# The first two inner tiles of a feed-forward stage, cut by token tile

## The chip, the cores and the metric

The kernel runs on one core of a Trainium2 chip. The metric is the device time of one execution in microseconds. Three runs of the kernel before took 2502.68 to 2506.76 us, with a median of 2505.02.

## The reference

Two transformer stacks of two layers each, on 256 tokens of width 1024, in single precision. The first stack has in each layer a feed-forward stage, a token mixer and a second feed-forward stage. These four feed-forward stages are what is changed. Their core:

```python
def _swiglu(h, w_gate, w_up, w_down):
    return (jax.nn.silu(h @ w_gate) * (h @ w_up)) @ w_down

def first_block(x, c, ...):
    cond = jax.nn.silu(c)
    for l in range(DEPTH):
        mod = cond @ w_ada[l] + b_ada[l]
        sh1, sc1, g1, sh2, sc2, g2, sh3, sc3, g3 = jnp.split(...)
        y = _swiglu(_modulate(x, sh1, sc1), ffn1_w_gate[l], ffn1_w_up[l], ffn1_w_down[l])
        x = _post_norm(x, y, g1, FFN_RES, ln_gain[l, 0], ln_bias[l, 0])
        y = _token_mixer(_modulate(x, sh2, sc2), w_in[l], w_out[l])
        x = _post_norm(x, y, g2, 1.0, ln_gain[l, 1], ln_bias[l, 1])
        y = _swiglu(_modulate(x, sh3, sc3), ffn2_w_gate[l], ffn2_w_up[l], ffn2_w_down[l])
        x = _post_norm(x, y, g3, FFN_RES, ln_gain[l, 2], ln_bias[l, 2])
    return x
```

`_modulate` is `x * (1 + scale) + shift`. The inner width is 2816. The second stack (a mixer with attention and pooling, a convolution mixer, and two stages of 16 experts) follows and is not touched.

## The kernel before

The program is written out by hand for each engine: every engine runs its own list in order, and semaphores join them. The 256 tokens are two token tiles of 128 (0 and 1), the width of 1024 is eight slices of 128.

**Where a stage's input comes from.** VectorE normalizes one token tile after the other into `x_tok` (`norm`, lines 1507 to 1550, with a square root on ScalarE, `root`, line 1150). TensorE transposes tile 0 into psum banks 4 and 5 and tile 1 into banks 6 and 7 (`turn_tile`, line 673; `pn_x` says that a tile is there). ScalarE scales all of tile 0 into `uT` (`turn_first`, line 1140), and half of tile 1 (`turn_tiles`, line 1128); VectorE does the other half of tile 1 (line 1472). `uT` holds slices x 256 tokens.

**Products in three passes.** The products of these stages use numbers rounded to a shorter single-precision type ("fp32r" in the trace, here: the rounded type). Each operand is split into a rounded part (`hi`) and the rest (`lo`), and hi x hi, lo x hi and hi x lo are summed in psum. `u_hi` is made by one rounding of four slices on ScalarE (line 1137) and one on VectorE (line 1482), `u_lo` by VectorE (line 1490). The weights are split likewise: `hi` on ScalarE (lines 1177 and 1189), `lo` on VectorE (lines 1558 and 1571). All these tensors lie in `parts`.

**The loop.** The inner width is 22 inner tiles of 128. `gate_up(t)` makes the gate in the first half of a psum bank and the up part in the second, with 2 x 3 x 8 = 48 products of 256 columns (line 706). Then come the SiLU on ScalarE, the hidden values on VectorE, and `down(t)`, 12 products of 512 columns (line 718). TensorE's order in a stage is `gate_up(0)`, `gate_up(1)`, `down(0)`, then `gate_up(t + 1)`, `down(t)` in a loop of five rounds with four tiles each, and the last `down`. Beside it, VectorE multiplies rows of another matrix (line 1434), and SyncE's queue fetches weights as slots come free.

**The start of a stage.** TensorE transposes tile 0, then tile 1, waits until all of `uT` and `u_hi` is there (`turned`), and begins `gate_up(0)`. In the first stage the input is loaded and not normalized; there the products wait for the first rounded weights. In the other three, both tiles come one after the other from the norm.

## Time and profile before

| | |
|---|---|
| Median of three runs | 2505.02 us |
| Lowest and highest | 2502.68, 2506.76 us |
| The profiled execution | 2502.31 us, span 2500.5 us |
| Busy: TensorE products, weight loads | 2046.9 us (82%), 1298.4 us (52%) |
| Busy: VectorE, ScalarE | 1118.8 us (45%), 528.7 us (21%) |
| DMA | mean 303 GB/s |

The profile is one execution; its span is the time from its first to its last instruction. PE is TensorE's products, PEld its weight loads, DVE VectorE, ACT ScalarE, SPq a transfer issued by SyncE. Products overlap in the array, so the time from one start to the next is shorter than the length shown of one. In the timeline a row merges neighbouring instructions of one kind: `x96` are 96 of them, and the time is from the first's start to the last's end. Idle time before a row stands in brackets, with what ended it. A plain product stands in the trace as two instructions, a rounded one and a transpose as one.

### The profile page before, as it was taken

To read this page: it belongs to the slowest core of one execution; us is meant where nothing else is said; L and a number is where in the kernel's file an instruction comes from. 1 tells how busy PE (TensorE), PEld (TensorE's weight loads), DVE (VectorE), ACT (ScalarE), POOL (GpSimd) and SP (SyncE) were. 2 spreads that over 40 slices of the span, in tenths; PEclk is the share of its full clock that TensorE was granted. 3 is DMA by queue.
4 is the path that set the end of the run, shared out by engine and by line. 5 is a ranking of instruction groups with operands and counts; after the bars stand their busy time and mean duration, and the time that the engine had idled before them with its cause. 6 is when DMAs were issued, how large, how long until landed. Compare 5 with 4: busy or idle time off the path is not lost.

```text
span 2500.5 us, 33381 instructions
## 1 busy us (share of the span) xinstructions
PE 2046.9 (82%) x12372; PEld 1298.4 (52%) x12372; DVE 1118.8 (45%) x1724; ACT 528.7 (21%) x860; POOL 65.2 (3%) x96
## 2 busy tenths in 40 slices
PE   6998988998999898999996776666669686777775
PEld 4997455997899444899864221111148331111111
DVE  3887676888778666788533200000022320000002
ACT  3333133333433132433241000000010110000000
POOL 1000000000000000000200000000000000000000
PEclk8999998999999899899997888888889798777777
DMA  9986765888588665887623999999993389999996
GB/s 340 328 301 243 278 228 177 300 289 310 201 315 291 220 228 188 309 318 269 220 93 134 410 410 410 410 410 409 410 331 152 134 343 410 409 410 410 410 410 261
DMA packets 289371, 758.03 MB, mean 303 GB/s; under 512 B 17616, under 2 KB 125424, under 8 KB 289184
## 3 DMA queue, kind: packets, MB, share of 16 engines
q1 hardware_dynamic: 282368, 737.34, 78.5%
q0 software_dynamic: 6688, 19.78, 2.4%
q8 instruction: 36, 0.59, 0.1%
q14 instruction: 23, 0.19, 0.0%
q10 hardware_dynamic: 256, 0.13, 0.0%
HBM read 756.01 MB, written 1.18 MB: 303 GB/s over the span
## 4 chain that ended last, share of the span: by engine, by line
PE 54%; DMA 21%; SPq 13%; DVE 6%; issue 3%; ACT 2%; DVEq 1%; ACTq 0%
PE psum L706 21%; DMA W<-in_w_exp_up 16%; SPq L502 12%; PE psum L718 10%; PE psum L746 5%; PE psum L767 4%; PE psum L1101 3%; PE psum L1040 3%; DMA W_mod<-in_mod_w 2%; DMA W<-in_w_exp_down 1%; PE psum L942 1%; PE psum L679 1%; ACT uT L1147 1%; SPq L506 1%; PE psum L1052 1%
## 5 line engine op out<-in xcount | busy, mean ns | idle before, releaser
L706 PE MATMUL psum<-parts 128*128 128x256 f32 x4224 | 529.5, 286 | 14.9 <-DVE parts L1558 7.6
L706 PEld LDWEIGHTS psum<-parts 128*128 128x128 f32 x4224 | 526.9, 195 | 22.5 <-issue 16.2
L1040 PE MATMUL psum<-W,scr 128*32 128x512 f32 x2048 | 320.2, 728 | 176.0 <-DMA W<-in_w_exp_up 160.9
L1434 DVE SCALAR_TENSOR_TENSOR mod_acc<-W_mod,cond,mod_acc 128x1024 f32<-128x1024 f32 x196 | 251.8, 1285 | 50.7 <-issue 28.2
L1940 DVE TENSOR_TENSOR scr<-scr,psum 128x256 f32<-128x256 f32 x32 | 13.5, 422 | 583.2 <-ACT scr L1384 583.2
L1040 PEld LDWEIGHTS psum<-W,scr 128*32 128x32 f32 x2048 | 51.8, 118 | 416.7 <-DMA W<-in_w_exp_up 335.8
L718 PE MATMUL psum<-parts 128*128 128x512 f32 x1056 | 257.8, 393 | 0.0
L1558 DVE TENSOR_TENSOR parts<-W,parts 128x1024 fp32r<-128x1024 f32 x176 | 207.1, 1220 | 56.8 <-ACT parts L1177 56.8
L1065 PE MATMUL psum<-W,scr 128*32 128x256 f32 x2048 | 175.0, 491 | 60.8 <-DMA W<-in_w_exp_down 43.7
L718 PEld LDWEIGHTS psum<-parts 128*128 128x128 f32 x1056 | 192.6, 188 | 45.3 <-DVE parts L1571 8.2
L1177 ACT ACTIVATE parts<-W 128x1024 fp32r<-128x1024 f32 x176 | 175.7, 1051 | 46.4 <-issue 46.4
L767 PE MATMUL psum<-W,uT 128*128 128x512 f32 x384 | 174.7, 612 | 3.3 <-DVE uT L1478 3.3
L1065 PEld LDWEIGHTS psum<-W,scr 128*32 128x32 f32 x2048 | 69.8, 135 | 161.7 <-DMA W<-in_w_exp_down 88.3
L1077 PE MATMUL psum<-scr 128*128 128x512 f32 x256 | 123.0, 625 | 31.6 <-DVE scr L1953 29.6
L1384 ACT ACTIVATE scr<-psum 128x256 f32<-128x256 f32 x32 | 12.3, 384 | 614.2 <-PE psum L1040 614.2
L1953 DVE COPY scr<-psum 32x256 f32<-32x256 f32 x64 | 27.2, 426 | 243.9 <-PE psum L1065 243.5
L767 PEld LDWEIGHTS psum<-W,uT 128*128 128x128 f32 x384 | 74.3, 197 | 92.4 <-issue 92.3
L1196 ACT ACTIVATE att<-psum 128x256 f32<-128x256 f32 x88 | 33.8, 384 | 380.9 <-PE psum L706 380.9
L1571 DVE TENSOR_TENSOR parts<-W,parts 128x1024 fp32r<-128x1024 f32 x88 | 107.3, 1220 | 10.3 <-ACT parts L1189 10.3
L1189 ACT ACTIVATE parts<-W 128x1024 fp32r<-128x1024 f32 x88 | 92.9, 1056 | 43.7 <-PE psum L718 43.7
L1077 PEld LDWEIGHTS psum<-scr 128*128 128x128 f32 x256 | 47.9, 197 | 96.5 <-issue 48.7
L679 PE MATMUL psum<-k_ident,x_tok 128*128 128x128 f32 x160 | 33.5, 380 | 67.3 <-DVE x_tok L1542 62.7
(283 smaller groups left out, 1694.5 us busy)
## 6 DMA issues: line engine op xcount, KB each, us to landing
W<-in_w_exp_down SPq DMA_DIRECT2D x128, 1024.0 KB
W<-in_w_exp_gate SPq DMA_DIRECT2D x256, 512.0 KB, 14.2
W<-in_w_exp_up SPq DMA_DIRECT2D x256, 512.0 KB, 15.7
W_mod<-in_mod_w SPq DMA_DIRECT2D x123, 1024.0 KB, 5.3
W<-in_ffn_w_gate SPq DMA_DIRECT2D x44, 1024.0 KB, 9.6
W<-in_ffn_w_up SPq DMA_DIRECT2D x44, 1024.0 KB, 12.1
W<-in_ffn_w_down SPq DMA_DIRECT2D x44, 1024.0 KB, 9.3
W<-in_w_in SPq DMA_DIRECT2D x24, 1024.0 KB, 8.6
```

Of the source, the lines that this page charges most:

```text
L502: sp.dma_start(W[:, s, D * n:D * n + D], w[layer, ds(e, 1), P * s:P * s + P, :] .rearrange("a p n -> p (a n)")).then_inc(landed[s], 16)
L706: ins = pe.matmul(psum[:, 4 + t % 2, S * g:S * g + S], w[:, t % 2, g, kc, :], u[:, kc, :], start=(n == 0 and kc == 0), stop=(n == 2 and kc ...
L718: ins = pe.matmul(psum[:, 2 * tt + h, :], h_[:, t % 2, P * tt:P * tt + P], w[:, t % 2, 512 * h:512 * h + 512], start=(t == 0 and n == 0), ...
L746: ins = pe.matmul(psum[:, 2 * tt + h, :], src[:, kc, P * tt:P * tt + P], w[:, kc % 2, 512 * h:512 * h + 512], start=(kc == 0), stop=(kc == ...
L767: ins = pe.matmul(psum[:, bank, :], uT[:, kc, P * t:P * t + P], part(W[:, s, :], 0, 4, 512)[:, kc % 4, :], start=(kc == 0), stop=(kc == KC ...
L1040: ins = pe.matmul(psum[32 * q:32 * q + 32, 4, :].rearrange("p (g n) -> p g n", g=2), xe_now[:, kc, :], w[:, :, q, :], start=(kc == 0), sto ...
L1065: ins = pe.matmul(psum[32 * q:32 * q + 32, 6, 0:256], e_hT[:, c % 2, 32 * (c // 2):32 * (c // 2) + 32], part(W[:, s, :], 0, 2, D)[:, c % 2 ...
L1077: ins = pe.matmul(psum[:, 2 * tt + h, :], GT[:, P * tt:P * tt + P], R[:, 512 * h:512 * h + 512], start=first, stop=True, skip_group_check= ...
L1177: ins = act.activation(gu_hi[:, t % 2, g, :, :], part(W[:, b + g, :], 0, KC, STEP)[:, :, P * (t % 2):P * (t % 2) + P], copy)
L1434: ins = dve.scalar_tensor_tensor(acc[:, :], w, col, acc[:, :], mul, add)
L1558: ins = dve.tensor_tensor(gu_lo[:, t % 2, g, :, :], part(W[:, b + g, :], 0, KC, STEP)[:, :, P * (t % 2):P * (t % 2) + P], gu_hi[:, t % 2, ...
L1571: dve.tensor_tensor(d_lo[:, t % 2, :], part(W[:, b + 2, :], 0, 2, D)[:, t % 2, :], d_hi[:, t % 2, :].bitcast(F32), sub).then_inc(lo_d, 1)
```

## The change

Three things change in the four feed-forward stages, and nothing else.

- TensorE: the first two passes of inner tiles 0 and 1 are cut in two by token tile. `first_tokens(t)` multiplies token tile 0 (128 columns), `other_tokens(t)` token tile 1 and then the third pass for all 256 columns. In the three later stages, `first_tokens(0)` stands ahead of the transposes of token tile 1.
- ScalarE: token tile 0 of `u_hi` is rounded at once in `turn_first`, in all eight slices, with a new semaphore `u_first`. The square root of token tile 1 is put between slices 5 and 6 of tile 0. The later rounding covers token tile 1 alone.
- VectorE: its rounding covers token tile 1 alone, and `u_lo` waits for `u_first`.

```diff
@@ -301,6 +301,7 @@
         lo_gu = sem("gate_up_low")
         lo_d = sem("down_low")
         u_low = sem("uT_low")
+        u_first = sem("uT_high_first_tile")
         pe_gu = sem("pe_gate_up")
         act_silu = sem("act_silu")
         dve_h = sem("dve_hidden")
@@ -693,6 +694,32 @@
 
             def ffn(l, k):
                 f0 = 1 + l * (2 * TILES) + k * TILES
+
+                def products(t, g, n, c0, c1):
+
+                    w, u = ((gu_hi, u_hi), (gu_lo, u_hi), (gu_hi, u_lo))[n]
+                    for kc in range(KC):
+                        ins = pe.matmul(psum[:, 4 + t, S * g + c0:S * g + c1], w[:, t, g, kc, :], u[:, kc, c0:c1],
+                                        start=(g == n == kc == c0 == 0), stop=(g == 1 and n == 2 and kc == KC - 1), skip_group_check=True)
+                    return ins
+
+                def first_tokens(t):
+
+                    pe.wait_ge(lo_gu, f0 + (t + 1))
+                    for g in range(2):
+                        for n in range(2):
+                            products(t, g, n, 0, P)
+
+                def other_tokens(t):
+
+                    for g in range(2):
+                        for n in range(2):
+                            products(t, g, n, P, S)
+                    pe.wait_ge(u_low, l * 2 + (k + 1))
+                    for g in range(2):
+                        ins = products(t, g, 2, 0, S)
+                    ins.then_inc(pe_gu, 1)
+
                 def gate_up(t, i=0):
 
                     pe.wait_ge(lo_gu, f0 + i * 4 + (t + 1))
@@ -700,8 +727,6 @@
                         pe.wait_ge(dve_h, f0 + i * 4 + (t - 1))
                     for g in range(2):
                         for n, (w, u) in enumerate(((gu_hi, u_hi), (gu_lo, u_hi), (gu_hi, u_lo))):
-                            if t == 0 and g == 0 and n == 2:
-                                pe.wait_ge(u_low, l * 2 + (k + 1))
                             for kc in range(KC):
                                 ins = pe.matmul(psum[:, 4 + t % 2, S * g:S * g + S], w[:, t % 2, g, kc, :],
                                                 u[:, kc, :], start=(n == 0 and kc == 0),
@@ -722,8 +747,18 @@
                             ins.then_inc(acc_t0, 1)
                     ins.then_inc(pe_down, 1)
 
-                gate_up(0)
-                gate_up(1)
+                turn = 6 * l + 4 * k + 1
+                turn_tile(turn, 0)
+                if turn == 1:
+                    turn_tile(turn + 1, 1)
+                pe.wait_ge(u_first, 2 * l + k + 1)
+                first_tokens(0)
+                if turn > 1:
+                    turn_tile(turn + 1, 1)
+                first_tokens(1)
+                turned(4 * l + 3 * k)
+                other_tokens(0)
+                other_tokens(1)
                 down(0)
                 with pe.Fori(0, PAIRS) as i:
                     for t in range(1, 5):
@@ -906,14 +941,10 @@
                                     start=True, stop=True)
             ins.then_inc(pe_cols, 1)
             for l in range(LAYERS):
-                turn_tiles(6 * l + 1)
-                turned(l * 4)
                 ffn(l, 0)
                 turn_tiles(6 * l + 3)
                 turned(l * 4 + 1)
                 mixer(l)
-                turn_tiles(6 * l + 5)
-                turned(l * 4 + 3)
                 ffn(l, 1)
 
 
@@ -1134,10 +1165,10 @@
                     ins = act.activation(uT[:, kc, P:S], src, copy, bias=u_shift[:, kc:kc + 1], scale=u_scale[:, kc:kc + 1])
                 if split:
                     act.drain()
-                    ins = act.activation(u_hi[:, 0:4, :], uT[:, 0:4, :], copy)
+                    ins = act.activation(u_hi[:, 0:4, P:S], uT[:, 0:4, P:S], copy)
                 ins.then_inc(tr_act, 1)
 
-            def turn_first(inst, s):
+            def turn_first(inst, s, split=False, between=lambda: None):
 
                 act.wait_ge(cols_ready, s + 1)
                 for kc in range(KC):
@@ -1145,7 +1176,12 @@
                         act.wait_ge(tr_pe, inst * 4 + kc // 4 + 1)
                     src = psum[:, 4 + kc // 4, P * (kc % 4):P * (kc % 4) + P]
                     ins = act.activation(uT[:, kc, 0:P], src, copy, bias=u_shift[:, kc:kc + 1], scale=u_scale[:, kc:kc + 1])
+                    if kc == 5:
+                        between()
                 ins.then_inc(tr_first, 1)
+                if split:
+                    act.drain()
+                    act.activation(u_hi[:, :, 0:P], uT[:, :, 0:P], copy).then_inc(u_first, 1)
 
             def root(s, t):
 
@@ -1155,8 +1191,11 @@
             def norm_turn(s, inst, split=False):
 
                 root(s - 1, 0)
-                turn_first(inst, s)
-                root(s - 1, 1)
+                if split:
+                    turn_first(inst, s, True, lambda: root(s - 1, 1))
+                else:
+                    turn_first(inst, s)
+                    root(s - 1, 1)
                 turn_tiles(inst, s, split)
 
             def weights(l, k, t, i=0):
@@ -1295,7 +1334,7 @@
             act.wait_ge(zeroed, 3)
             for l in range(LAYERS):
                 if l == 0:
-                    turn_first(0, 0)
+                    turn_first(0, 0, True)
                     turn_tiles(0, 0, split=True)
                     for t in range(2):
                         high_gate_up(0, 0, t)
@@ -1477,11 +1516,11 @@
                     src = psum[:, 7, P * (kc % 4):P * (kc % 4) + P]
                     ins = dve.tensor_scalar(uT[:, kc, P:S], src, u_scale[:, kc:kc + 1], u_shift[:, kc:kc + 1], mul, add)
                 if split:
-                    dve.wait_ge(tr_first, 1 + UT_TURNS.index(inst))
                     dve.drain()
-                    ins = dve.tensor_copy(u_hi[:, 4:8, :], uT[:, 4:8, :])
+                    ins = dve.tensor_copy(u_hi[:, 4:8, P:S], uT[:, 4:8, P:S])
                 ins.then_inc(tr_dve, 1)
                 if split:
+                    dve.wait_ge(u_first, 1 + [0, 3, 4, 7].index(inst))
                     dve.drain()
                     for h in (1, 0):
                         if h == 0:
```

**TensorE at the start of layer 0's second feed-forward stage.** `k_ident,x_tok` are the transposes of a token tile, `parts` the rounded operands; a name in brackets is a semaphore. Before:

```order
L679 MATMUL psum<-k_ident,x_tok 128x128 [waits x_tok_tiles]
L679 MATMUL psum<-k_ident,x_tok 128x128 x7
L679 MATMUL psum<-k_ident,x_tok 128x128 [waits x_tok_tiles]
L679 MATMUL psum<-k_ident,x_tok 128x128 x7
L706 MATMUL psum<-parts 128x256 [waits uT_half_dve,gate_up_low,uT_half_act,uT_first_tile]
L706 MATMUL psum<-parts 128x256 x15
L706 MATMUL psum<-parts 128x256 [waits uT_low]
L706 MATMUL psum<-parts 128x256 x31
L706 MATMUL psum<-parts 128x256 [waits gate_up_low]
L706 MATMUL psum<-parts 128x256 x47
L718 MATMUL psum<-parts 128x512 [waits dve_hidden,down_low]
```

After:

```order
L680 MATMUL psum<-k_ident,x_tok 128x128 [waits x_tok_tiles]
L680 MATMUL psum<-k_ident,x_tok 128x128 x7
L702 MATMUL psum<-parts 128x128 [waits gate_up_low,uT_high_first_tile]
L702 MATMUL psum<-parts 128x128 x31
L680 MATMUL psum<-k_ident,x_tok 128x128 [waits x_tok_tiles]
L680 MATMUL psum<-k_ident,x_tok 128x128 x7
L702 MATMUL psum<-parts 128x128 [waits gate_up_low]
L702 MATMUL psum<-parts 128x128 x31
L702 MATMUL psum<-parts 128x128 [waits uT_half_dve,uT_half_act,uT_first_tile]
L702 MATMUL psum<-parts 128x128 x31
L702 MATMUL psum<-parts 128x256 [waits uT_low]
L702 MATMUL psum<-parts 128x256 x15
```

The transposes of tile 1 have moved behind 32 products of 128 columns that wait for `u_first` alone. Another 32 stand between these transposes and the wait for all of `uT` (`uT_half_dve`), and the third pass is behind the narrow ones. In the first stage the transposes of both tiles stand ahead of the first product, as before.

**ScalarE at the same place.** `uT<-psum` is the scaling of one slice, `rstd<-inv` a square root, `parts<-uT` the rounding. Before:

```order
L1153 ACTIVATE rstd<-inv 128x1 [waits norm_variance]
L1147 ACTIVATE uT<-psum,u_shift,u_scale 128x128 [waits turned_banks,scale_plus_one]
L1147 ACTIVATE uT<-psum,u_shift,u_scale 128x128 x3
L1147 ACTIVATE uT<-psum,u_shift,u_scale 128x128 [waits turned_banks]
L1147 ACTIVATE uT<-psum,u_shift,u_scale 128x128 x3
L1153 ACTIVATE rstd<-inv 128x1 [waits norm_variance]
L1134 ACTIVATE uT<-psum,u_shift,u_scale 128x128 [waits turned_banks]
L1134 ACTIVATE uT<-psum,u_shift,u_scale 128x128 x3
L1137 ACTIVATE parts<-uT 128x1024
```

After:

```order
L1189 ACTIVATE rstd<-inv 128x1 [waits norm_variance]
L1178 ACTIVATE uT<-psum,u_shift,u_scale 128x128 [waits turned_banks,scale_plus_one]
L1178 ACTIVATE uT<-psum,u_shift,u_scale 128x128 x3
L1178 ACTIVATE uT<-psum,u_shift,u_scale 128x128 [waits turned_banks]
L1178 ACTIVATE uT<-psum,u_shift,u_scale 128x128
L1189 ACTIVATE rstd<-inv 128x1 [waits norm_variance]
L1178 ACTIVATE uT<-psum,u_shift,u_scale 128x128 x2
L1184 ACTIVATE parts<-uT 128x8x128
L1165 ACTIVATE uT<-psum,u_shift,u_scale 128x128 [waits turned_banks]
L1165 ACTIVATE uT<-psum,u_shift,u_scale 128x128 x3
L1168 ACTIVATE parts<-uT 128x4x128
```

The second square root has moved up by two slices, and there are two roundings, of 1024 and 512 columns, in place of one of 1024.

## Rows read from the trace of the kernel before

**Rows 1.** The page, engines' busy time and TensorE's clock in 40 slices.
```profile
PE 2046.9 (82%) x12372; PEld 1298.4 (52%) x12372; DVE 1118.8 (45%) x1724; ACT 528.7 (21%) x860; POOL 65.2 (3%) x96
PEclk8999998999999899899997888888889798777777
```

**Rows 2.** The page: chain that ended last, by line, and line 706.
```profile
PE psum L706 21%; DMA W<-in_w_exp_up 16%; SPq L502 12%; PE psum L718 10%; PE psum L746 5%; PE psum L767 4%; PE psum L1101 3%; PE psum L1040 3%; DMA W_mod<-in_mod_w 2%; DMA W<-in_w_exp_down 1%; PE psum L942 1%; PE psum L679 1%; ACT uT L1147 1%; SPq L506 1%; PE psum L1052 1%
L706 PE MATMUL psum<-parts 128*128 128x256 f32 x4224 | 529.5, 286 | 14.9 <-DVE parts L1558 7.6
```

**Rows 3.** The first stage's loop; per engine busy us (instructions), clock, DMA, GB/s.
```profile
60.00:230.00 170.00, 170.00 (x1220) 157.84 (x1219) 136.04 (x159) 61.85 (x75) 4.90 (x6) 1.00 0.84 297
```

**Rows 4.** Timeline, start of the first stage; start, length, engine, line.
```profile
36.63 1.06 ACT L1137 ACTIVATE parts<-uT 128x1024 fp32r<-128x1024 f32 x1
...
37.59 3.88 ACT L1177 ACTIVATE parts<-W 128x1024 fp32r<-128x1024 f32 x4
...
42.09 14.09 PEld L706 LDWEIGHTS psum<-parts 128*128 128x128 f32 x96 [7.82 <-issue]
...
56.10 2.60 PEld L718 LDWEIGHTS psum<-parts 128*128 128x128 f32 x12
```

**Rows 5.** Timeline, start of layer 0's second stage.
```profile
412.16 2.90 ACT L1147 ACTIVATE uT<-psum,u_shift,u_scale 128x128 f32<-128x128 f32 x8 [7.28 <-PE psum L679]
...
414.92 0.24 ACT L1153 ACTIVATE rstd<-inv 128x1 f32<-128x1 f32 x1
...
416.30 1.97 PE L679 MATMUL psum<-k_ident,x_tok 128*128 128x128 f32 x8 [3.80 <-DVE x_tok L1542]
417.44 1.51 ACT L1134 ACTIVATE uT<-psum,u_shift,u_scale 128x128 f32<-128x128 f32 x4 [2.29 <-PE psum L679]
419.02 1.06 ACT L1137 ACTIVATE parts<-uT 128x1024 fp32r<-128x1024 f32 x1
...
419.74 0.69 DVE L1482 CAST parts<-uT 128x1024 fp32r<-128x1024 f32 x1
...
420.52 2.36 DVE L1490 TENSOR_TENSOR parts<-uT,parts 128x1024 fp32r<-128x1024 f32 x2
...
420.66 14.23 PEld L706 LDWEIGHTS psum<-parts 128*128 128x128 f32 x96 [2.80 <-issue]
434.81 2.60 PEld L718 LDWEIGHTS psum<-parts 128*128 128x128 f32 x12
```

**Rows 6.** Slices of 1 us in which the clock rose; line 706's PE, PEld, then clock.
```profile
47.00:48.00 1.00, 1.00 (x7) 1.00 (x7) 0.58 1.00 401
...
426.00:427.00 1.00, 1.00 (x7) 1.00 (x7) 0.64 1.10 347
```

**Rows 7.** Timeline of weight loads: loop, transposes, plain products of 64 columns.
```profile
437.46 5.93 PEld L706 LDWEIGHTS psum<-parts 128*128 128x128 f32 x48
443.31 2.60 PEld L718 LDWEIGHTS psum<-parts 128*128 128x128 f32 x12
...
411.40 0.86 PEld L679 LDWEIGHTS psum<-k_ident,x_tok 128*128 128x128 f32 x8 [3.11 <-DVE x_tok L1542]
416.29 1.56 PEld L679 LDWEIGHTS psum<-k_ident,x_tok 128*128 128x128 f32 x8 [4.03 <-DVE x_tok L1542]
...
1294.15 1.86 PEld L992 LDWEIGHTS psum<-scr 128*128 128x128 f32 x16
```

**Rows 8.** Lines 706 and 658: one weight load's ns, least, median, most.
```profile
L706 PEld LDWEIGHTS psum<-parts x4224: 187/192/338, 42.1 to 1195.6; 128*128 128x128 f32 x192
...
L658 PEld LDWEIGHTS psum<-mod_acc,k_ones x224: 106/107/110, 81.8 to 1186.7; 128*32 128x32 f32 x112
```

**Rows 9.** Timeline: one plain product of 128 columns, and the next one.
```profile
894.49 0.39 PE L790 MATMUL psum<-scr,qm 128*128 128x128 f32 x2
894.71 0.60 PE L791 MATMUL psum<-scr,qm 128*128 128x256 f32 x2
```

**Rows 10.** Timeline: line 706's first products in layer 1's second stage.
```profile
1007.61 14.29 PEld L706 LDWEIGHTS psum<-parts 128*128 128x128 f32 x96 [2.80 <-issue]
```

## The prediction

> **What bounds the kernel now.** I read the page's busy shares and clock line first, then its costliest groups, then stretches of the four feed-forward stages, and last the timeline where each of them begins.
>
> The reader is to see that TensorE is the busiest engine, at 82% of the span, and that line 706, the gate and up products that are changed here, alone makes 21% of the chain that ended last [rows 1, 2]. Inside a feed-forward loop TensorE is busy 170.00 us of 170.00 at the full clock, while VectorE has 20% to spare and the DMA engines 16% [rows 3]. So whatever is added to or taken from TensorE's products at the start of such a stage moves the whole rest of the program; nothing behind it takes it back.
>
> Next, how a stage begins. In layer 0's second one, TensorE transposes token tile 1 at 416.30, ScalarE and VectorE scale and round until 420.4, and the 96 products of the first two inner tiles run from 420.66 until the first down product's weights at 434.81 [rows 5]. These 4.4 us between the transposes and the products, and the wait for tile 1 ahead of them, are the gap that the change wants to fill.
>
> **What is done to the number of products.** Before, each of the two inner tiles takes 48 products of 256 columns (2 matrices, 3 passes, 8 slices). After, passes 1 and 2 are cut in token tiles: 64 products of 128 columns and 16 of 256 for each inner tile. That is 160 instead of 96 instructions, with the same columns in sum, and each of the 64 added ones brings a weight load of its own. 64 products of 128 columns stand ahead of the point where all of uT must be ready, and behind that point stand 64 of 128 and 32 of 256 columns: 96 again, as many as before. So the change gains only if a product of 128 columns is cheaper than one of 256. That one price decides.
>
> **The price of one product.** The loop's 48 products take from 437.46 to 443.31, 0.122 us each, of which streaming 256 columns at 2.4 GHz is 0.107 [rows 7]. No rounded product of 128 columns is in the trace, so I bound it. What a weight load costs shows where the columns are few: 16 plain products of 64 columns, which stream in 0.027 to 0.053 us, still load their weights in 1.86 us, (1.86 - 0.19)/15 = 0.111 each [rows 7]. The load of rounded weights lasts a median 192 ns, as the 128-wide plain ones do (0.19), and 32 columns of weights last 107 [rows 8]: 85 ns for 96 more columns, or 0.113 us for 128, whatever the type. So the nearest rows say that a 128-column product waits for its weights and takes 0.11 us, hardly less than the 0.122 of a 256-column one. I take 0.11.
>
> The cheap end: if the load were wholly hidden, half the columns save 0.053 of 0.122 us, 0.069 each. The dear end: a plain product of 128 columns is two instructions and takes 894.71 - 894.49 = 0.22 us [rows 9]; if the rounded type loses its single pass at so few columns, that is its price.
>
> The Trainium skill ("TensorE: Matmul & The Clock Gate", section on LDWEIGHTS) puts a weight load at its columns over 1.2 GHz, an estimate of 0.107 us for 128, which rows 7 and 8 agree with. The same page's section "Back-to-back issue gap" speaks against me: in a stream of pairs it gives 81 ns a product at 128 columns. By that figure (and 0.107 at half clock) the working below would give an estimate of -0.7 us in each later stage and +2.3 in the first, +0.2 in sum instead of +18.6. No run here has a rounded product that narrow.
>
> **The clock.** At the start of a stage the granted clock is half. It rose at 47.8 us in the first stage (0.58 in the slice from 47) and at 426.7 in the second (0.64 from 426), 5.7 and 6.0 us after the products began [rows 6]. At half clock, 128-wide weights take (1.56 - 0.23)/7 = 0.19 us, against (0.86 - 0.14)/7 = 0.10 at full [rows 7]; I take 0.20 for a product of 128 columns there. I let the clock rise as long after the first product as it does now.
>
> **The three later stages (those whose input is a norm).** Times are those of layer 0's second stage.
> - ScalarE scales tile 0 from 412.16 for 2.90 us [rows 5]. The square root of tile 1 (0.24 us, at 414.92) now goes between slices 5 and 6, at the time it had, so tile 1's x_tok is as early as before, or up to 0.35 us earlier where ScalarE was late. Two slices of 0.36 follow, to 415.9, then the rounding of 1024 columns (1.06 as in rows 5): the first products can start at 417.1. ScalarE was idle here until 417.44, so the rounding itself is hidden. If it were not, tile 1's turn would feel it.
> - TensorE: 32 products; 6.0 us at half clock hold 30, two more make 423.3. Only then come the 8 transposes of tile 1, ready since 416.30 and now queued behind the products: 0.86, to 424.2. They are 7 us late, which is the added wait: the second half of uT, on ScalarE and VectorE, is waited for by the 96 products behind. It is made in 1.51 + 0.07 + about 0.6 (half of 1.06 and its start), so by 426.5. Meanwhile the second 32 products run 3.5 us, to 427.7: that wait is covered by 1.2 us. u_lo, 2.4 us on VectorE, is there by 429.0, needed at 431.2. The cover is gone if a product costs less than 0.07 us.
> - Then 64 x 0.11 + 32 x 0.122 = 10.9 us, to 438.6, against 434.8 before. **+3.8 us.** I take it for each of the three; the last of them has the same length of 14.29 us for its 96 loads [rows 10]. Sum +11.4.
>
> **The first stage.** It has no gap to fill: the input is there at the start and the products wait for the rounded weights. ScalarE rounds uT at 36.63 in one piece of 1.06 and the weights from 37.59 [rows 4]; now it rounds 1024 and 512 columns, 0.6 more, so the products start at 42.7 and not 42.1. Then 5.7 us at half clock hold 28 of the 128 narrow products, 100 x 0.11 = 11.0, and 32 x 0.122 = 3.9: 63.3 against 56.1. **+7.2 us.** VectorE's cast gets half as long, which nobody waits for.
>
> **Other edits.** The psum start flag moved to one product, the semaphore and the shifted wait of u_low: nothing, they add no busy instruction. SyncE and GpSimd queues are not reordered; the weights they fetch come free later with TensorE's work, and at 84% DMA share in the loop they catch up.
>
> **Sum.** 7.2 + 11.4 = +18.6 us. The profiled execution took 2502.31 us (span 2500.5); that is 2.7 below the median of 2505.02. Against the median: 2505.0 + 18.6 = **2523.6 us**.
>
> **Rivals.**
> - **The dear product.** Each narrow one costs 0.22 us, 0.43 at half clock. For: it is what a product of 128 columns costs in the only type for which the trace has one, and every rounded product now has 256 columns or more. Against: its weight load is no longer than the plain one's. A later stage: 14 in 6.0 us, 18 x 0.22 to 427.1, transposes 0.9, 32 x 0.22 to 434.9, 64 x 0.22 + 3.9 to 452.9: +18.1. The first: 42.7 + 5.7 + 115 x 0.22 + 3.9 = 77.6: +21.5. In sum +75.8, 2581 us.
> - **The clock stays low.** The narrow products run at half clock throughout. For: during tile 1's transposes, 128 columns wide too, it was low (they took 1.56 and not 0.86, [rows 7]). Against: it is 1.00 throughout the loop. If it rose only behind the narrow products, a later stage would end at 417.1 + 64 x 0.20 + 1.6 + 64 x 0.20 + 32 x 0.21 = 451.0, +16.2, the first at 42.7 + 25.6 + 6.8 = 75.1, +19.0: +68, 2573 us.
> - **Not slower: the weight loads hide.** The mechanism is TensorE loading the next weights within the 0.069 us of a narrow product; it decides below about 0.08. For: the loop's 0.122 is only 0.015 above streaming, so loads do overlap. Against: [rows 7, 8]. A later stage: 32 x 0.107 at half clock to 420.5, transposes 1.6 to 422.1, uT ready 424.4, second products to 424.7, 64 x 0.069 + 3.9 to 433.0: -1.8. The first: 53 products in 5.7 us, 75 x 0.069 + 3.9 to 57.5: +1.4. In sum -4.0, 2501 us. By the 81 ns of the Trainium skill's page, the same mechanism would end at no change.
>
> **Chances.** Forecast 0.53; dear product 0.30; low clock 0.05; hidden loads 0.12, of which 0.07 faster and 0.05 the same. A measurement of this kernel can tell about 0.2%, 5 us, from no change. So faster 0.07, same 0.05, slower 0.88. The range leaves out the hidden loads and holds the rest: 2508 (the forecast with the clock rising some microseconds earlier in each stage) to 2590 (the dear product with 9 us for a lost overlap).
>
> **What would show it.** The distance between narrow products at full clock: 0.11 (forecast), 0.22 (dear), 0.07 (hidden). The first narrow product of layer 0's second stage 0.8 us behind the time at which tile 1's transposes start now; the transposes of tile 1 about 7 us later than now; no idle time ahead of the products behind uT; the granted clock back at 1.00 some 6 us after the first narrow product; the loops unchanged, 5.85 us for 48 products. I am wrong if a narrow product costs less than 0.10 or more than 0.13 us, or if a later loop absorbs the delay.

## The result: 41 us slower, and the profile after

The changed kernel took a median of 2547.82 us (2544.24 to 2553.47, five runs), the kernel before 2506.74 us in the same comparison. The ratio is 1.0171, with a 95% interval of 1.0159 to 1.0184: slower by 41.1 us. The forecast was 18.6 us slower and a range of 2508 to 2590; the direction was right and the size was missed by a factor of 2.2.

The profiled execution of the changed kernel took 2552.04 us, 49.7 more than that of the kernel before. On its page, the first two lines answer to [rows 1], the others show where the products went. Line 702 is the new `products`, line 731 the loop's `gate_up`.

```profile
PE 2087.0 (82%) x12628; PEld 1346.3 (53%) x12628; DVE 1118.0 (44%) x1724; ACT 531.3 (21%) x864; POOL 64.9 (3%) x96
...
PEclk6999898999899899899997988888879888888887
...
L731 PE MATMUL psum<-parts 128*128 128x256 f32 x3840 | 473.2, 283 | 0.0
...
L702 PEld LDWEIGHTS psum<-parts 128*128 128x128 f32 x640 | 103.4, 258 | 21.6 <-ACT parts L1184 12.9
```

The 4 x 160 products now take 103.4 us. The 4 x 96 that they replace took 55.6: 14.09, 14.23 and 14.29 by [rows 4, 5, 10], and 12.97 in layer 1's first stage. That is 48 us more, of which only some stands in what used to be idle time. The busy share of TensorE is 82% as before and tells nothing of this. The rows of the kernel before that are needed for the two later stages, and the first transposes behind the first stage:

```profile
241.03 1.57 PEld L679 LDWEIGHTS psum<-k_ident,x_tok 128*128 128x128 f32 x8 [5.71 <-issue]
...
621.98 1.57 PEld L679 LDWEIGHTS psum<-k_ident,x_tok 128*128 128x128 f32 x8 [7.89 <-issue]
...
631.71 12.97 PEld L706 LDWEIGHTS psum<-parts 128*128 128x128 f32 x96 [2.80 <-issue]
644.61 2.60 PEld L718 LDWEIGHTS psum<-parts 128*128 128x128 f32 x12
...
998.35 0.86 PEld L679 LDWEIGHTS psum<-k_ident,x_tok 128*128 128x128 f32 x8 [3.11 <-DVE x_tok L1542]
...
1021.83 2.60 PEld L718 LDWEIGHTS psum<-parts 128*128 128x128 f32 x12
```

Now the changed kernel. The weight loads show how a stage begins: start, length, engine, line. First the first stage, then layer 0's second (its answers of before are in [rows 5, 7]), then layer 1's first.

```profile
32.51 3.11 PEld L680 LDWEIGHTS psum<-k_ident,x_tok 128*128 128x128 f32 x16 [0.60 <-DVEq L1837]
44.28 30.05 PEld L702 LDWEIGHTS psum<-parts 128*128 128x128 f32 x160 [8.66 <-issue]
74.26 2.60 PEld L743 LDWEIGHTS psum<-parts 128*128 128x128 f32 x12
...
428.89 0.86 PEld L680 LDWEIGHTS psum<-k_ident,x_tok 128*128 128x128 f32 x8 [3.11 <-DVE x_tok L1581]
434.43 6.90 PEld L702 LDWEIGHTS psum<-parts 128*128 128x128 f32 x32 [4.68 <-ACT parts L1184]
441.28 1.57 PEld L680 LDWEIGHTS psum<-k_ident,x_tok 128*128 128x128 f32 x8
442.83 22.09 PEld L702 LDWEIGHTS psum<-parts 128*128 128x128 f32 x128
464.85 2.60 PEld L743 LDWEIGHTS psum<-parts 128*128 128x128 f32 x12
...
657.40 6.90 PEld L702 LDWEIGHTS psum<-parts 128*128 128x128 f32 x32 [3.82 <-ACT parts L1184]
664.25 1.57 PEld L680 LDWEIGHTS psum<-k_ident,x_tok 128*128 128x128 f32 x8
665.80 15.12 PEld L702 LDWEIGHTS psum<-parts 128*128 128x128 f32 x128
```

The reader is to see two things. The 128 products behind tile 1's transposes took 22.09 us in one stage and 15.12 in another, though they are the same instructions with no wait among them. And the 32 ahead of the transposes took 6.90 both times, 0.214 us each, which is the price at half clock. The granted clock explains the difference; of each such row, here and below, the third number from the end is the clock:

```profile
68.00:69.00 1.00, 1.00 (x7) 1.00 (x7) 0.50 0.00 0
69.00:70.00 1.00, 1.00 (x9) 1.00 (x8) 0.74 0.00 0
...
457.00:458.00 1.00, 1.00 (x7) 1.00 (x7) 0.50 0.23 3
458.00:459.00 1.00, 1.00 (x8) 1.00 (x7) 0.68 0.07 16
...
666.00:668.00 2.00, 2.00 (x15) 2.00 (x16) 0.79 0.00 0
...
1052.00:1054.00 2.00, 2.00 (x18) 2.00 (x17) 0.86 1.10 349
```

In the kernel before, the clock rose 5.7 and 6.0 us after the first product in layer 0's two stages [rows 6], and 3.2 and 6.2 us after it in layer 1's (at 634.9 and 1013.8):

```profile
634.00:635.00 1.00, 1.00 (x6) 1.00 (x6) 0.53 0.00 0
...
1013.00:1014.00 1.00, 1.00 (x7) 1.00 (x7) 0.59 1.11 349
```

Now it rose 25.2 us after it in the first stage (at 69.5), 24.2 in the second (458.6), 9.4 in the third (666.8) and 10.1 in the fourth (1052.6). In the first two it came only after the first wide products, the third passes of 256 columns, had begun: 4.7 and 2.1 us after they did (at 64.8 and 456.5).

A small table, from the first weight load of tile 0's transposes to that of the first down product, in us. The last three rows are runs told below.

| | stage 1 | stage 2 | stage 3 | stage 4 | sum of the differences |
|---|---|---|---|---|---|
| before | 25.08 | 23.41 | 22.63 | 23.48 | |
| changed | 41.75 | 35.96 | 28.84 | 29.01 | +41.0 |
| every narrow product streams its columns twice | 32.86 | 27.39 | 27.54 | 27.00 | +20.2 |
| changed, clock up at the start | 29.88 | 24.50 | 24.22 | 24.21 | +8.2 |
| before, clock up at the start | 22.58 | 20.25 | 20.23 | 21.21 | -10.3 |

The stages account for 41.0 of the 49.7 us between the two profiled executions. That the medians differ by about as much, 41.1, is in part luck: which stages get the clock late is not the same in every execution, as the first experiment shows. Nothing behind them took any of it back: from the first down product of the first stage to the next transposes it is 184.94 us (74.26 to 259.20), against 184.93 before. The other 9 us of the profiled execution lie outside the changed stages: 1.5 in the start of the kernel, 1.9 in the two mixers together and 5.3 behind the first stack, and the last of these, whose code no run changes, took between 1478.7 and 1485.6 us in the profiles of all these kernels.

### The profile page after: what moved, and what is told of

Its sections match the earlier page's. It is cut to its first block, busy times and chain, and to the rows that moved or that the text cites. A ratio compares the mean times of both kernels' runs of the same rounds, so it can differ in the third digit from the quotient of the medians.

```text
span 2550.2 us, 33901 instructions
## 1 busy us (share of the span) xinstructions
PE 2087.0 (82%) x12628; PEld 1346.3 (53%) x12628; DVE 1118.0 (44%) x1724; ACT 531.3 (21%) x864; POOL 64.9 (3%) x96
## 4 chain that ended last, share of the span: by engine, by line
PE 55%; DMA 21%; SPq 12%; DVE 5%; issue 3%; ACT 2%; DVEq 1%; ACTq 0%
PE psum L731 18%; DMA W<-in_w_exp_up 16%; SPq L503 11%; PE psum L743 9%; PE psum L781 5%; PE psum L702 4%; PE psum L802 3%; PE psum L1132 3%; PE psum L1071 3%; DMA W_mod<-in_mod_w 3%; SPq L507 1%; DMA W<-in_w_exp_down 1%; PE psum L973 1%; PE psum L680 1%; PE psum L1083 1%
## 5 line engine op out<-in xcount | busy, mean ns | idle before, releaser
L731 PEld LDWEIGHTS psum<-parts 128*128 128x128 f32 x3840 | 471.3, 192 | 6.2
L731 PE MATMUL psum<-parts 128*128 128x256 f32 x3840 | 473.2, 283 | 0.0
L1071 PEld LDWEIGHTS psum<-W,scr 128*32 128x32 f32 x2048 | 53.4, 120 | 401.0 <-DMA W<-in_w_exp_up 314.4
L1096 PE MATMUL psum<-W,scr 128*32 128x256 f32 x2048 | 155.5, 432 | 99.3 <-DMA W<-in_w_exp_down 84.2
L743 PEld LDWEIGHTS psum<-parts 128*128 128x128 f32 x1056 | 192.7, 188 | 45.2 <-DVE parts L1610 8.2
L1216 ACT ACTIVATE parts<-W 128x1024 fp32r<-128x1024 f32 x176 | 175.7, 1051 | 46.4 <-issue 46.4
L1108 PE MATMUL psum<-scr 128*128 128x512 f32 x256 | 137.1, 685 | 31.7 <-DVE scr L1992 29.6
L1096 PEld LDWEIGHTS psum<-W,scr 128*32 128x32 f32 x2048 | 60.2, 120 | 186.7 <-DMA W<-in_w_exp_down 131.4
L702 PE MATMUL psum<-parts 128*128 128x128 f32 (+1 forms) x640 | 104.5, 343 | 20.5 <-ACT parts L1184 12.0
L702 PEld LDWEIGHTS psum<-parts 128*128 128x128 f32 x640 | 103.4, 258 | 21.6 <-ACT parts L1184 12.9
L1610 DVE TENSOR_TENSOR parts<-W,parts 128x1024 fp32r<-128x1024 f32 x88 | 107.3, 1219 | 10.3 <-ACT parts L1228 10.3
L1108 PEld LDWEIGHTS psum<-scr 128*128 128x128 f32 x256 | 53.9, 223 | 104.0 <-issue 56.7
```

Of the source, the lines that this page charges most:

```text
L702: ins = pe.matmul(psum[:, 4 + t, S * g + c0:S * g + c1], w[:, t, g, kc, :], u[:, kc, c0:c1], start=(g == n == kc == c0 == 0), stop=(g == 1 ...
L731: ins = pe.matmul(psum[:, 4 + t % 2, S * g:S * g + S], w[:, t % 2, g, kc, :], u[:, kc, :], start=(n == 0 and kc == 0), stop=(n == 2 and kc ...
L743: ins = pe.matmul(psum[:, 2 * tt + h, :], h_[:, t % 2, P * tt:P * tt + P], w[:, t % 2, 512 * h:512 * h + 512], start=(t == 0 and n == 0), ...
L1071: ins = pe.matmul(psum[32 * q:32 * q + 32, 4, :].rearrange("p (g n) -> p g n", g=2), xe_now[:, kc, :], w[:, :, q, :], start=(kc == 0), sto ...
L1096: ins = pe.matmul(psum[32 * q:32 * q + 32, 6, 0:256], e_hT[:, c % 2, 32 * (c // 2):32 * (c // 2) + 32], part(W[:, s, :], 0, 2, D)[:, c % 2 ...
L1108: ins = pe.matmul(psum[:, 2 * tt + h, :], GT[:, P * tt:P * tt + P], R[:, 512 * h:512 * h + 512], start=first, stop=True, skip_group_check= ...
```

## Experiments

The theory after the result was: the price of a narrow product at full clock is as forecast, but while narrow products run, the clock comes back much later, and a narrow product at half clock costs 0.21 us. The rivals: narrow products are dear at any clock; the transposes and pauses between them keep the clock down; the number of products does.

### One part undone: the first stage whole again

```diff
                 if turn == 1:
                     turn_tile(turn + 1, 1)
-                pe.wait_ge(u_first, 2 * l + k + 1)
-                first_tokens(0)
-                ...
+                    turned(4 * l + 3 * k)
+                    pe.wait_ge(u_first, 1)
+                    pe.wait_ge(u_low, 1)
+                    gate_up(0)
+                    gate_up(1)
+                else:
                 ...
```

> The changed kernel with the first feed-forward stage's two inner tiles multiplied whole again (the three later stages as changed). Clock theory (narrow products cost 0.11 us at full clock, 0.21 at half, and the clock comes back late while they run): the first stage's 96 products take 14.0 us instead of 30.0 for its 160, so 16 us less than the changed kernel, 25 us above the one before. Dear-product theory (a narrow product costs more than a wide one whatever the clock): the same 16 us, so this run only weighs the part; it falls if the gain is below 13 us.

Measured: 2531.05 us, ratio to before 1.0095 (1.0073 to 1.0118), so 25.1 above before and some 16 to 17 below the changed kernel. The first stage took 24.83 us. Two of the three stages left as changed took 29.47 and 28.62, the third 35.74: in this execution it was another stage than in the changed kernel's whose clock came late. So the late clock is no property of one stage. Both theories expected the same time here; the run weighs the first stage and does not choose between them.

### The cut alone, nothing ahead of anything

```diff
                 turn_tile(turn, 0)
-                if turn == 1:
-                    turn_tile(turn + 1, 1)
+                turn_tile(turn + 1, 1)
                 pe.wait_ge(u_first, 2 * l + k + 1)
-                first_tokens(0)
-                if turn > 1:
-                    turn_tile(turn + 1, 1)
-                first_tokens(1)
                 turned(4 * l + 3 * k)
+                first_tokens(0)
+                first_tokens(1)
                 other_tokens(0)
```

> The products cut by token tile as changed, but nothing ahead of anything: both token tiles are transposed and all of uT and u_hi is awaited before the first narrow product. Clock theory: the clock still comes back late, after 9 us at the earliest and behind the first wide products at the latest, in all four stages, so 160 products take 22.6 to 30 us against 14.2: 8 to 16 us more in each stage, 2540 to 2568 us. Rival (the late clock comes from the transposes and pauses between the narrow products): the clock is back 6 us after the first product, 160 products take 6.0 + 11.0 + 3.9 = 21 us in each stage, +7 each, 2535 us, with the granted clock at 1.00 from then on.

Measured: 2574.1 us, ratio 1.027 (1.0247 to 1.0292), 6 us above the upper end that the clock theory gave. All four stages were of the slow kind: 41.13, 38.46, 38.22 and 38.29 us. Layer 0's second, weight loads and then clock:

```profile
436.46 29.62 PEld L702 LDWEIGHTS psum<-parts 128*128 128x128 f32 x160 [2.53 <-issue]
466.02 2.60 PEld L743 LDWEIGHTS psum<-parts 128*128 128x128 f32 x12
...
450.00:452.00 2.00, 2.00 (x11) 2.00 (x11) 0.50 0.12 7
...
460.00:462.00 2.00, 2.00 (x17) 2.00 (x17) 0.81 0.00 0
462.00:464.00 2.00, 2.00 (x20) 2.00 (x20) 1.00 0.01 4
```

160 products without a pause, and the clock is back after 24 us. So the rival that blames transposes and pauses falls; if anything they helped, since with them the clock came early in four of the six later stages seen, and here in none. This is the worst of all kernels, 26 us above the changed one, but only a part of these 26 us is the gap that the changed kernel fills. Where the clock is late in both, in layer 0's second stage, the products ahead of the transposes gain 2.5 us (38.46 against 35.96); in layer 1's two stages the difference of 9.4 and 9.3 is mostly the clock.

### The same products, each streaming its columns twice

```diff
+                        if c1 - c0 == P:
+                            out_, cols_ = part(psum[:, 4 + t, :], S * g, 2, P), u[:, kc, c0:c1].unsqueeze(1).to_broadcast([P, 2, P])
+                        else:
+                            out_, cols_ = psum[:, 4 + t, S * g:S * g + S], u[:, kc, :]
-                        ins = pe.matmul(psum[:, 4 + t, S * g + c0:S * g + c1], w[:, t, g, kc, :], u[:, kc, c0:c1],
+                        ins = pe.matmul(out_, w[:, t, g, kc, :], cols_,
```

> The changed kernel with the same order and number of products, but every product of 128 columns streams its 128 columns twice (256 columns, both halves of the gate or up part of the bank; the second copy goes where the other token tile belongs, so the sums are not the reference's). Clock theory: twice the streaming is faster, as the clock comes back about 6 us after the first product in each stage. Layer 0's second stage: 6.5 + 0.9 + 128 x 0.122 = 23.0 us from first product to first down product instead of 30.4; first stage 6 + 132 x 0.122 = 22.1 instead of 30.0; the other two 23 instead of 23.4. In sum 16 us less than the changed kernel, about 2531 us. Rival (the number of products and the pauses set the clock, not what they stream): the clock rises where it does in the changed kernel, no gain, 1 to 3 us more for 0.122 instead of 0.11.

Measured: 2526.11 us, ratio 1.0081 (1.0055 to 1.0107). Order and number of products are those of the changed kernel, the streamed columns are twice as many in the narrow ones, and it is some 22 us faster, where the clock theory expected 16. Its sums are not those of the reference, as the second copy of the columns goes where the other token tile belongs. In layer 0's second stage:

```profile
422.32 5.69 PEld L706 LDWEIGHTS psum<-parts 128*128 128x128 f32 x32 [4.69 <-ACT parts L1188]
427.95 0.90 PEld L680 LDWEIGHTS psum<-k_ident,x_tok 128*128 128x128 f32 x8
428.82 15.41 PEld L706 LDWEIGHTS psum<-parts 128*128 128x128 f32 x128
444.16 2.60 PEld L747 LDWEIGHTS psum<-parts 128*128 128x128 f32 x12
...
425.00:426.00 1.00, 1.00 (x7) 1.00 (x6) 0.00 (x0) 0.00 (x0) 0.00 (x0) 0.50 1.03 414
426.00:427.00 1.00, 1.00 (x9) 1.00 (x9) 0.00 (x0) 0.00 (x0) 0.00 (x0) 0.78 1.02 406
427.00:428.00 1.00, 1.00 (x11) 1.00 (x10) 0.00 (x0) 0.00 (x0) 0.00 (x0) 1.00 1.03 410
```

The clock rose at 426.4, 4.1 us after the first product (4.4 in the first stage), and the three later stages are alike within 0.6 us. The rival of the number of products falls. It is what a product streams that differs, and the clock that follows.

### The changed kernel with the clock up at the start

TensorE's waits are filled with plain products of 512 columns on constants, into psum banks that are free and are overwritten later. In the first try they were too many:

```diff
+                def fill(n, bank):
+                    for _ in range(n):
+                        pe.matmul(psum[:, bank, :], ident[:, :], K["decay"][:, 0:2, :].rearrange("p a b -> p (a b)"), start=True, stop=True,
+                                  skip_group_check=True)
...
+                if turn == 7:
+                    fill(16, 7)
                 turn_tile(turn, 0)
                 if turn == 1:
                     turn_tile(turn + 1, 1)
+                    pe.wait_ge(tr_first, 1)
+                    fill(8, 4)
+                else:
+                    fill(8, 7)
```

> The changed kernel with plain products of 512 columns on constants, into psum banks that are free, in TensorE's waits ahead of the first narrow product (8 of them in each stage, and 16 more ahead of token tile 0's transposes in layer 1's first stage), so that the clock is up when the narrow products start. Their results are overwritten. Clock theory: narrow products run at 0.11 us throughout; first stage 18 us instead of 30, later stages from tile 0's transposes to the first down product 24.5 us instead of 36, 29 and 29: 8 us above the kernel before, about 2515 us. If narrow products cost more than 0.11 at full clock too, or if they bring the clock down again, it stays near the changed kernel, above 2535 us.

Measured: 2534.67 us, ratio 1.0110 (1.0089 to 1.0131), 20 us above what was expected and just under the 2535 that was named for the other case; the trace has to tell. The clock was at 1.00 in all four stages from the first narrow product on, but I had sized the filling by instructions and not by products, and a plain product is two instructions of 0.43 us. It ran past the wait it was to fill: 16 of them before layer 1's first stage took 13.9 us in a wait of 7.5. What the run does settle is the price. In the first stage:

```profile
45.78 18.07 PEld L708 LDWEIGHTS psum<-parts 128*128 128x128 f32 x159 [0.24 <-issue]
63.78 2.60 PEld L749 LDWEIGHTS psum<-parts 128*128 128x128 f32 x12
```

These are 159 of the 160 products (the first stands 0.43 us ahead of them), 32 of them wide. To the first down product it is 18.00 us, so (18.00 - 32 x 0.122)/127 = 0.111 us for a narrow one at full clock. The 32 ahead of tile 1's transposes, which have no wide ones among them, give (423.07 - 419.48)/32 = 0.112 in the run after the next, whose lines follow below. The dear product (0.22) is ruled out.

The filling was then sized to the waits: 7 ahead of layer 1's first stage, 4 behind tile 0's transposes in the later stages, and 5 in the first stage, there right behind the transposes and without the wait for `tr_first`.

> As e4, but with the filling products sized to the waits that they stand in (a plain product of 512 columns counts 0.86 us at full clock: 7 of them ahead of tile 0's transposes in layer 1's first stage, 4 between the two tiles' transposes, 5 in the first stage), since in e4 they ran past the point where the narrow products could start. Clock theory: the cut alone is left, with 0.113 us a narrow product: first stage +4.8 us, each later stage +1.4 us from tile 0's transposes to the first down product, +9 us in sum over the kernel before: about 2515 us, 20 us under e4. Rival (something of the cut besides the clock costs as much): above 2525 us.

Measured: 2530.53 us, ratio 1.0093 (1.0078 to 1.0109), 15 us above the expectation and, as a time, on the side of its rival (above 2525). The three later stages were as expected (24.51, 24.22, 24.22 us), the first was not: 41.15 us. There the filling had ended 2.7 us before the first narrow product:

```profile
43.00:45.00 2.00, 0.41 (x4) 0.44 (x4) 2.00 (x3) 1.98 (x3) 0.00 (x0) 1.00 1.07 388
45.00:50.00 5.00, 5.00 (x28) 5.00 (x27) 2.85 (x3) 1.19 (x1) 0.00 (x0) 0.55 1.04 413
50.00:60.00 10.00, 10.00 (x48) 10.00 (x49) 0.00 (x0) 0.00 (x0) 0.00 (x0) 0.50 0.79 263
60.00:68.00 8.00, 8.00 (x40) 8.00 (x39) 0.00 (x0) 0.00 (x0) 0.00 (x0) 0.50 0.00 0
```

The first narrow products started at full clock, lost it within a microsecond, and did not get it back for over 20 us. Two more filling products shorten that gap:

```diff
-                    fill(5, 3)
+                    fill(7, 3)
```

> As e7, with 7 filling products instead of 5 in the first stage, so that they end within 1 us of the first narrow product. In e7 they ended 2.7 us ahead of it, the clock fell at about 45 us and the 160 products took 29.4 us; in e4, where the filling ran into them, 18.4. Clock theory: 18.4 us in the first stage, 11 us less than e7, 9 us above the kernel before in sum (first +5.5, later ones +1.1 each), about 2517 us. If the length of the first stage does not follow the clock at its start, it stays at 2530 us.

Measured: 2518.18 us, ratio 1.0057 (1.0037 to 1.0077), where about 2517 was expected. The same stretch:

```profile
43.00:45.00 2.00, 0.87 (x8) 0.90 (x9) 2.00 (x2) 1.98 (x3) 0.00 (x0) 1.00 1.09 377
45.00:50.00 5.00, 5.00 (x47) 5.00 (x46) 2.39 (x3) 0.73 (x1) 0.00 (x0) 1.00 1.03 410
50.00:60.00 10.00, 10.00 (x91) 10.00 (x90) 1.65 (x4) 2.97 (x4) 0.00 (x0) 1.00 0.84 283
...
44.10 18.18 PEld L708 LDWEIGHTS psum<-parts 128*128 128x128 f32 x160 [2.19 <-issue]
...
419.48 3.65 PEld L708 LDWEIGHTS psum<-parts 128*128 128x128 f32 x32 [1.84 <-ACT parts L1195]
423.07 0.86 PEld L680 LDWEIGHTS psum<-k_ident,x_tok 128*128 128x128 f32 x8
```

160 identical products: 29 us in the one kernel, 18.18 in the other. What differs ahead of them is five or seven filling products, and TensorE idle for 2.7 or 1.4 us behind them. With the clock up, the changed stages are 8.2 us longer than those of the kernel before (table): still slower.

The 8.2 us are those of the profiled execution, which is the fastest of six (2509.76 to 2527.56); its mean granted clock is 0.906, that of the slowest 0.879. By the medians of this comparison (2518.18 and 2504.81) the kernel is 13.4 us slower than before. Whether a stage lost the clock in the slower executions is not shown.

### The kernel before with the clock up at the start

If the clock is what counts, filling the waits must also help where nothing is cut.

```diff
+                if turn == 7:
+                    fill(7, 7)
                 turn_tile(turn, 0)
+                if turn > 1:
+                    fill(4, 7)
                 turn_tile(turn + 1, 1)
+                if turn > 1:
+                    pe.wait_ge(tr_first, 1 + UT_TURNS.index(4 * l + 3 * k))
+                    fill(3, 4)
+                else:
+                    fill(5, 3)
                 turned(4 * l + 3 * k)
                 gate_up(0)
```

> The kernel before, uncut, with the same filling in TensorE's waits at the start of the four feed-forward stages (also 3 products behind tile 1's transposes). Clock theory: the first 96 products run at full clock, 11.7 us instead of 14.0, 14.2, 12.9 and 14.2: 8.5 us less than the kernel before, 2497 us, ratio 0.9966. If the clock comes back 6 us after the first rounded product whatever ran before it, there is no gain (0.999 to 1.001).

Measured: 2496.22 us, ratio 0.9959 (0.9944 to 0.9974). All three later stages took 20.24 us, where they had taken 22.6 to 23.5; the expectation of 2497 holds. Its first stage is the other half of the comparison above. The same five filling products ended 2.1 us before the first wide product, and here too the clock was lost, at 45.0:

```profile
44.00:45.00 1.00, 1.00 (x11) 1.00 1.02 403
45.00:46.00 1.00, 1.00 (x8) 0.51 1.06 422
...
48.00:49.00 1.00, 1.00 (x9) 0.78 1.01 401
```

With wide products it was back at 48.4, after 3.4 us; with narrow ones, after the same filling, it was lost at 45.5 and back at 69.4 (0.81 in the slice from 69), after 23.9.

The same ahead of the two token mixers of the first stack:

```diff
+                fill(5, 7)
+                turn_tile(6 * l + 3, 0)
+                fill(4, 7)
+                turn_tile(6 * l + 4, 1)
+                pe.wait_ge(tr_first, 1 + UT_TURNS.index(4 * l + 1))
+                fill(1, 4)
-                turn_tiles(6 * l + 3)
```

> As e5, and the same in the waits ahead of the two token mixers of the first stack (5 products ahead of tile 0's transposes, 4 between the tiles', 1 behind). Clock theory: the mixers' first projections, which ran 4.5 us at half clock, gain 2.2 us each: 4.5 us less than e5, about 2493 us. If not, the same as e5.

Measured: 2492.53 us, ratio 0.9946 (0.9930 to 0.9963). That is 3.7 us below the run before, but the two intervals overlap; the direction fits, the size is not shown. In the traces the mixers' first 48 instructions are a part that gains; in layer 0's mixer, in the run before and in this one:

```profile
250.57 23.86 PE L786 MATMUL psum<-W,uT 128*128 128x512 f32 x48 [1.67 <-DVE uT L1493]
...
247.77 20.84 PE L786 MATMUL psum<-W,uT 128*128 128x512 f32 x48 [0.80 <-DVE uT L1498]
```

And with the first stage's gap closed as in the changed kernel:

> As e6 (the kernel before, filled ahead of the four feed-forward stages and the two mixers), with 7 instead of 5 filling products in the first stage. Clock theory: its 96 products run at full clock throughout, 11.8 us instead of 13.0: 1.2 us less than e6, about 2491 us, the lowest of all. If the filling delays the products, the first stage is longer than in e6 (23.8 us from the transposes to the first down product).

Measured: 2491.09 us, ratio 0.9941 (0.9926 to 0.9956). The first stage's 96 products now take 11.51 us (43.80 to 55.31), 0.120 each, instead of 14.0:

```profile
43.80 11.57 PEld L712 LDWEIGHTS psum<-parts 128*128 128x128 f32 x96 [1.41 <-issue]
55.31 2.60 PEld L724 LDWEIGHTS psum<-parts 128*128 128x128 f32 x12
```

This is the fastest kernel of the study, 13.7 us below the kernel before and about 57 below the changed one. Its four stages are 18.5 us shorter than those of the changed kernel with the clock up (10.3 + 8.2 by the table). That is about what cutting costs at one and the same clock; it would be 1.0 more if the fourth stage, where the clock was still half at tile 0's transposes, had taken the 20.24 us of the first filled run and not 21.21.

## Why the prediction was wrong, step by step

- **TensorE bounds these stages, and a delay is carried to the end: right.** The loop behind the first stage kept its length within 0.01 us, and nothing of the stages' 41.0 us was taken back.
- **96 products behind the last wait, as many as before: right.** 128 follow tile 1's transposes in one row, with no idle time among them, and u_hi and u_lo were never waited for.
- **The price of a narrow product at full clock, 0.11 us: right.** It is 0.112, against 0.120 for a wide one. By the Trainium skill ("TensorE: Matmul & The Clock Gate", section on LDWEIGHTS), where a weight load takes its columns over 1.2 GHz, an estimate for 128 columns is 0.107 us, close to it. The 81 ns of the same page's section "Back-to-back issue gap" do not hold for rounded operands here; the measurement decides.
- **The start of the first narrow product: right.** Tile 1's `x_tok` was done at 433.63, and the first narrow product began 0.80 us later. In the first stage the extra rounding cost 0.7 us (11.77 from the transposes' start to the products' start, 11.07 before), 0.6 forecast. The transposes of tile 1 ran 7.6 us after they were ready, about 7 forecast.
- **The price at half clock, 0.20 us: a little low.** It is 0.214.
- **"I let the clock rise as long after the first product as it does now": this step failed.** It is the term that was mis-sized: it made the sum 18.6 instead of 41. The clock rose 25.2, 24.2, 9.4 and 10.1 us after the first narrow product and not 6. In the first stage about 102 narrow products ran at half clock and not 28, which by 0.10 us each is 7.5 us, and 16 wide ones too, another 1.5; the measured stage is +16.7 against +7.2 forecast. In layer 0's second stage it is +12.55 against +3.8, in the two others +6.2 and +5.5 against +3.8. For layer 1's first stage I had taken the length of the others without a row of it; its 96 products took 12.97 us before and not 14.2 or 14.3, as the clock rose there after 3.2 us, which is 1.3 of the 2.4 us missing in that stage.
- **The 18.5 us that cutting costs at one clock** stand near the forecast 18.6, in which most of the added products ran at full clock. They bear out its price of a narrow product, not its clock.
- **The low clock as a rival** was the nearer account in two of the four stages (+19.0 and +16.2 worked out, +16.7 and +12.55 measured) and had a chance of only 0.05. In the two others the clock rose in the middle of the narrow products, so its 68 us were too much, as 18.6 was too little. I had argued against it with the loop, where the clock is 1.00; but the loop has no narrow products and tells nothing of them. The one row for it, tile 1's transposes at half clock, I cited and gave no weight.
- **The other rivals:** the dear product is ruled out by 0.112 us at full clock, the hidden loads by the same number.

What stays open is why the clock came back after 9 to 10 us in some stages of the changed kernel and after 24 in others, with the same instructions. It was early in four of six stages with tile 1's transposes among the narrow products, and late in all six that had none among them and no filling up to their start (the first stage, the four of the cut alone, and the first of the run whose filling ended early). In those four early stages the clock rose 0.6 to 2.0 us behind the last of tile 1's transposes (they ended at 665.8 and 1050.9 in the changed kernel, the clock rose at 666.9 and 1052.6); in the two late ones with such transposes it did not. I have not separated the transposes from chance.

## What to carry to other kernels

Before splitting products so that some can start early, count weight loads and not columns: a product too narrow to cover its weights costs as much as a wide one, here 0.112 us against 0.120, so two halves cost nearly twice the whole. Then ask at which clock the new products will run, and do not carry a clock's delay over from products of another shape; here, by the stages, 18.5 of the 41.0 us are what the added weight loads cost with the clock up in both kernels, and the other 22.5 come of the clock, which stayed down for longer than before. And where a dense engine waits a few microseconds for a norm, wide products on constants into a free psum bank, sized to end just before the wait does, brought the work behind them to full clock, for 13.7 us of 2505.

## What the runs showed of the hardware that I had not expected

- TensorE was busy without a gap at half clock for 24 us, while narrow products ran (0.50 in every slice from 45 to 69 us).
- Streaming twice the columns in the same number of products brought it back 4.1 us after the first of them, and the kernel got some 22 us faster.
- With five filling products and then 2.7 us without work ahead of them, 160 products took 29 us; with seven and 1.4 us, the same 160 took 18.18.
- A full clock that was lost within 1.4 us of the first rounded product was back after 3.4 us while products of 256 columns ran, and after 23.9 us where most had 128.
